# The third product of a routed expert as three fp32r products, its matrix's parts formed on three engines

## The edit

`down` becomes `thrice` as well: twelve fp32r matmuls of 128x512 instead of four in fp32. That needs a high and a low part of w2 and of the turned activations. ScalarE rounds and VectorE subtracts the first half of w2 (128x1024 each) and the activations; GpSimd does both steps for the second half, between its gather and its scatter, as soon as `down` of the block before has finished. There is one buffer for the parts of w2. The raw w2 now has three buffers in place of four, which are free once both halves are split, and the order of work on ScalarE and VectorE is rearranged: the turned activations are taken between the two halves of the next block's w1 and w3. The shared expert's w2 gets a place of its own, and the gate rows of the end are loaded behind the loop.

```diff
-    w2r = mem.at(M_R + 12288, RING, 2 * D)
+    w2r = mem.at(M_R + 12288, RAW, 2 * D)
     w13s = mem.at(M_R + 12288, 2, KT, FE)
-    SH = RING - 1
+    w2s = mem.at(M_SC + 2048, 2, D)
...
-        sp.dma_start(w2_at(SH), I["w_s2"][0].rearrange("(f p) n -> p f n", p=P)).then_inc(s_shw, 16)
+        sp.dma_start(w2s, I["w_s2"][0].rearrange("(f p) n -> p f n", p=P)).then_inc(s_shw, 16)
...
+    w2Hi, w2Lo = (halves(n, mem_at + 4 * o, 2, D) for n, o in (("e_w2hi", M_SC + 2048), ("e_w2lo", M_OA)))
+    gHi, gLo = (halves(n, mem_at + 4 * o, 2, P) for n, o in (("e_ghi", B0 + 512), ("e_glo", M_SC + 8192)))
     xHi, xLo = halves("e_xhi", wkvb_at, KT, P), halves("e_xlo", wkvb_at + 4 * 1024, KT, P)
...
-                if RING <= e - 2 < NE:
-                    sp.wait_ge(se["y"], blocks_to(e - 2 - RING))
+                if RAW <= e - 2 < NE:
+                    read = blocks_to(e - 2 - RAW)
+                    sp.wait_ge(se["l2V"], read)
+                    sp.wait_ge(se["l2P"], read)
                     load_w2(sp, e - 2)
...
+            for a in range(2):
+                sp.dma_start(g2b[:, a, :], S["mod_rows"][a:a + 1, 3 * D:4 * D].to_broadcast([P, D])).then_inc(s_g2, 16)
...
+                def second_w2():
+                    m = n - 1
+                    expert = entry(pool, EXPERT1, m, 1, NE)
+                    slot = entry(pool, SLOT, m, 0, RAW - 1)
+                    pool.wait_ge(s_rdy2, expert)
+                    if first and m == 0:
+                        pool.wait_ge(sh["y"], NT)
+                    else:
+                        pool.wait_ge(se["y"], m)
+                    pool.tensor_copy(w2Hi[:, 1, :], raw_w2(slot, 1)).then_inc(se["p2"], 1)
+                    pool.wait_ge(se["p2"], m + 1)
+                    hold(pool, 2)
+                    pool.tensor_tensor(w2Lo[:, 1, :], raw_w2(slot, 1), w2Hi[:, 1, :].bitcast(F32), ALU.subtract)\
+                        .then_inc(se["l2P"], 1)
+
                 due(pool, guard(-1), gather)
+                due(pool, guard(1), second_w2)
                 due(pool, guard(3), scatter)
...
                 def down():
-                    slot = entry(pe, SLOT2, n - 2, 0, RING - 1)
                     pe.wait_ge(se["te"], n - 1)
+                    pe.wait_ge(se["tl"], n - 1)
                     if not (isinstance(n, int) and n == 2):
                         pe.wait_ge(se["ye"], n - 2)
-                    for c in range(2):
-                        for f in range(2):
-                            rows_ = w2r[:, bass.ds(slot, 1), f * D + c * 512:f * D + (c + 1) * 512]
-                            mm = pe.matmul(pY[:, c * 512:(c + 1) * 512], gT[:, f, :],
-                                           rows_.rearrange("p o w -> p (o w)"), start=(f == 0), stop=(f == 1))
+                    for f in range(2):
+                        pe.wait_ge(se["l2P" if f else "l2V"], n - 1)
+                        for c in range(2):
+                            cols_ = slice(c * 512, (c + 1) * 512)
+                            mm = thrice(pY[:, cols_], gHi[:, f, :], gLo[:, f, :], w2Hi[:, f, cols_], w2Lo[:, f, cols_],
+                                        f == 0, f == 1)
                     mm.then_inc(se["y"], 1)
...
-                def next_w13():
-                    expert = entry(act, EXPERT1, n + 1, 1, NE)
-                    slot = entry(act, SLOT13, n + 1, 0, RAW - 1)
-                    if not (isinstance(n, int) and n == 0):
-                        act.wait_ge(se["u"], n)
-                    else:
-                        act.wait_ge(s_acc, 16 * NT)
-                    act.wait_ge(s_rdy13, expert)
-                    for a in range(2):
-                        round_w13(act, slot, (u + 1) % 2, a)
+                def next_w13(a):
+                    slot = entry(act, SLOT, n + 1, 0, RAW - 1)
+                    if a == 0:
+                        expert = entry(act, EXPERT1, n + 1, 1, NE)
+                        if not (isinstance(n, int) and n == 0):
+                            act.wait_ge(se["u"], n)
+                        else:
+                            act.wait_ge(s_acc, 16 * NT)
+                        act.wait_ge(s_rdy13, expert)
+                    round_w13(act, slot, (u + 1) % 2, a)
+
+                def first_w2():
+                    slot = entry(act, SLOT, n - 1, 0, RAW - 1)
+                    act.activation(w2Hi[:, 0, :], raw_w2(slot, 0), ACT.Copy).then_inc(se["h2"], 1)
...
-                    act.activation(gT.rearrange("p f t -> p (f t)"), pG[:, 0:256], ACT.Copy).then_inc(se["te"], 1)
+                    act.activation(gHi[:, :, :].rearrange("p f t -> p (f t)"), pG[:, 0:256], ACT.Copy)\
+                       .then_inc(se["te"], 1)
 
...
                 due(act, guard(0), take_x)
-                due(act, guard(-1), next_w13)
+                due(act, guard(-1), lambda: next_w13(0))
+                due(act, guard(1), take_g)
+                due(act, guard(-1), lambda: next_w13(1))
+                due(act, guard(1), first_w2)
                 due(act, guard(2), take_y)
-                due(act, guard(1), take_g)
                 due(act, guard(0), silu)
...
+                def low_g():
+                    dve.wait_ge(se["te"], n)
+                    dve.tensor_tensor(gLo[:, :, :].rearrange("p f t -> p (f t)"), pG[:, 0:256],
+                                      gHi[:, :, :].rearrange("p f t -> p (f t)").bitcast(F32), ALU.subtract)\
+                       .then_inc(se["tl"], 1)
+
+                def first_w2():
+                    slot = entry(dve, SLOT, n - 1, 0, RAW - 1)
+                    dve.wait_ge(se["h2"], n)
+                    dve.tensor_tensor(w2Lo[:, 0, :], raw_w2(slot, 0), w2Hi[:, 0, :].bitcast(F32), ALU.subtract)\
+                       .then_inc(se["l2V"], 1)
...
-                due(dve, guard(-1), next_w13)
+                due(dve, guard(-1), lambda: next_w13(0))
+                due(dve, guard(1), low_g)
+                due(dve, guard(-1), lambda: next_w13(1))
+                due(dve, guard(1), first_w2)
                 due(dve, guard(0), product)
```

More of the change, by code:

```diff
@@ L1654, in build @@
     gs, rank, m8, wsum = rsc[:, 384:392], rsc[:, 392:400], rsc[:, 400:408], rsc[:, 408:409]
-    cst = sb("cst", [P, 128 + 128 + 64 + 64 + 1 + 64 + 64 + 64 + 64])
+    cst = sb("cst", [P, 128 + 128 + 64 + 64 + 1 + 64 + 64 + 64])
     tri, ones = cst[:, 0:128], cst[:, 128:256]
@@ L1659, in build @@
     triX, triI = cst[0:NE, 385:449], cst[0:NE, 449:513]
-    step13, step2 = cst[:, 513:577], cst[:, 577:641]
+    step13 = cst[:, 513:577]
     recs = mem.at(M_SC + 8192, NT * TOPK, 2).bitcast(I32)
@@ L1675, in w2_at @@
     def w2_at(e):
-        return mem.at(M_R + 12288 + 2048 * (e % RING), 2, D)
+        return mem.at(M_R + 12288 + 2048 * (e % RAW), 2, D)
     s_cst = sem("s_cst")
@@ L1932, in route_vector @@
         select(dve, NT - 2)
-    g2b = modb[:, 0:2, :]
+    g2b = mem.at(M_R + 10240, 2, D)
     ysh = mem.at(M_OA + 2048, NT, D)
@@ L1943, in build @@
     omask = mem.at(M_OB + 2048, NE)
[L1944 to L1947, removed]
+    ecol, scol, icol, oblk, rcol = (small[:, 4 + n:5 + n] for n in range(5))
+    pCnt, pEnd, pList = bank(6)[0:NE, 0:1], bank(5)[:, 0:NE], bank(4)[0:1, 0:3 * P]
+    order = cst[0:1, 0:3 * P].bitcast(I32)
+    pend = cst[0:1, 3 * P:3 * P + NE].bitcast(I32)
     nblk = sb("nblk", [1, 1], I32)
@@ L1958, in build @@
     s_w13 = [sem(f"s_w13_{u}") for u in range(RAW)]
-    s_w2 = [sem(f"s_w2_{u}") for u in range(RING)]
+    s_w2 = [sem(f"s_w2_{u}") for u in range(RAW)]
+    s_g2 = sem("s_g2")
     w13_src = [I[n][0].rearrange("e (p k) n -> p e k n", k=KT) for n in ("w_e1", "w_e3")]
@@ L1967, in load_w2 @@
     def load_w2(sp, e):
-        sp.dma_start(w2_at(e), w2_src[:, e]).then_inc(s_w2[e % RING], 16)
+        sp.dma_start(w2_at(e), w2_src[:, e]).then_inc(s_w2[e % RAW], 16)
     def entry(eng, table, n, low, high):
         return eng.value_load(order[0:1, bass.ds(n + P * table, 1)], min_val=low, max_val=high)
-    ID, EXPERT1, SLOT13, SLOT2 = range(4)
+    ID, EXPERT1, SLOT = range(3)
     xg = [mem.at(B0 + 768 + 1024 * b, D) for b in range(2)]
@@ L1985, in build @@
     wLo13 = [halves(f"e_wlo13_{b}", mem_at + 4 * o, 2, KT, FE) for b, o in enumerate((M_R + 20480, M_OA + 6144))]
+    w2Hi, w2Lo = (halves(n, mem_at + 4 * o, 2, D) for n, o in (("e_w2hi", M_SC + 2048), ("e_w2lo", M_OA)))
+    gHi, gLo = (halves(n, mem_at + 4 * o, 2, P) for n, o in (("e_ghi", B0 + 512), ("e_glo", M_SC + 8192)))
     xHi, xLo = halves("e_xhi", wkvb_at, KT, P), halves("e_xlo", wkvb_at + 4 * 1024, KT, P)
-    held = sb("held", [1, 2])
+    held = sb("held", [1, 3])
     gi = [sb(f"gi{b}", [P, 1], I32) for b in range(2)]
     si = [sb(f"si{b}", [P, 1], I32) for b in range(2)]
-    names = ("gi", "si", "Tx", "xh", "xl", "h13", "l13", "u", "sl", "g", "Th", "te", "y", "ye", "z")
+    names = ("gi", "si", "Tx", "xh", "xl", "h13", "l13", "u", "sl", "g", "Th", "te", "tl", "h2", "l2V", "p2", "l2P", "y", "ye", "z")
```

(35 more changed lines are left out.)

## The program it belongs to

```python
scores = sigmoid(h @ w_router)                 # h: 640 tokens x 1024, 64 experts
idx, w = grouped_top_8(scores + router_bias)   # weights normalised, times 2.5
# the token rows are put in order of their expert, in blocks of 128 rows of one expert
def swiglu(x, w1, w3, w2):                     # w1, w3: 1024 x 256, w2: 256 x 1024
    return (silu(x @ w1) * (x @ w3)) @ w2
yd = [swiglu(xb, w_e1[e], w_e3[e], w_e2[e]) for xb, e in blocks]
routed = segment_sum(yd * wd, tokens)
out = x + g2 * (routed + swiglu(h, w_s1, w_s3, w_s2))
```

## Baseline

| what | before |
|---|---|
| time, median of 3 runs | 1664.03 us |
| the profiled execution's time | 1666.16 us |
| its span | 1664.4 us, granted clock 0.98 |
| TensorE matmuls busy | 1541.4 us (93%) |
| VectorE busy | 1018.1 us (61%) |
| ScalarE busy | 731.6 us (44%) |
| GpSimd busy | 683.7 us (41%) |
| DMA in the chain that ended last | 31%, of it the expert weights 30% |

### Its profile

The page is one execution under the profiler, slowest core; times in us unless marked ns, Lnnn a source line. Parts: engine busy times, 40 slices in busy tenths (PEclk is TensorE's granted clock), DMA queues, the critical chain, the costliest instruction groups (busy, mean ns, idle before and its releaser), DMA issues.

```text
span 1664.4 us, 25529 instructions
## 1 busy us (share of the span) xinstructions
PE 1541.4 (93%) x7727; PEld 1171.7 (70%) x7728; DVE 1018.1 (61%) x1610; ACT 731.6 (44%) x1083; POOL 683.7 (41%) x741
## 2 busy tenths in 40 slices
PE   7799788889989999989988999999999999999995
PEld 2688687778879999974544666666666666666662
DVE  2866688666667557544764666666656655665554
ACT  2523344334333232211224666666666566666550
POOL 1645276323214333410362445554546445544440
PEclk9999899989999999999999999999999999999997
DMA  9320100000016556436156879999999999999975
GB/s 331 108 101 3 38 1 1 1 1 1 1 26 178 152 145 227 136 116 221 39 217 229 321 255 329 314 351 341 333 329 360 339 327 340 343 331 328 343 257 204
DMA packets 126850, 333.71 MB, mean 200 GB/s; under 512 B 21156, under 2 KB 76584, under 8 KB 102056
## 3 DMA queue, kind: packets, MB, share of 16 engines
q1 hardware_dynamic: 104552, 288.09, 47.1%
q0 software_dynamic: 21440, 42.04, 10.3%
q10 hardware_dynamic: 784, 2.65, 0.4%
HBM read 316.54 MB, written 47.95 MB: 219 GB/s over the span
## 4 chain that ended last, share of the span: by engine, by line
DMA 31%; PE 19%; DVE 2%; SPq 1%; issue 1%; ACT 0%; ACTq 0%; DVEq 0%; POOL 0%; POOLq 0%
DMA mem<-in_w_e 30%; PE psum L1834 4%; PE psum L2317 3%; PE psum L1696 2%; PE psum L2298 2%; PE psum L2300 2%; PE psum L2299 2%; SPq L2224 1%; PE psum L2306 1%; PE psum L2056 1%; PE psum L2347 1%; DMA mem<-sums 0%; PE psum L1855 0%; DVE e_wlo L2420 0%; DMA sums<-mem_h,si 0%
## 5 line engine op out<-in xcount | busy, mean ns | idle before, releaser
L2420 DVE TENSOR_TENSOR e_wlo<-mem,e_whi 128x2048 fp32r<-128x2048 f32 x140 | 314.6, 2289 | 177.2 <-ACT e_whi L2012 177.0
L2012 ACT ACTIVATE e_whi<-mem 128x2048 fp32r (+1 forms) x140 | 260.5, 1908 | 108.2 <-SPq L2217 91.4
L2254 POOL TENSOR_TENSOR held<-nhalf 1x1 f32<-1x1 f32 x206 | 144.2, 700 | 297.7 <-ACT mem_h L2380 146.1
L2317 PE MATMUL psum<-mem 128*128 x560 | 253.4, 595 | 11.7 <-ACT mem L2388 11.6
L2298 PE MATMUL psum<-e_whi,e_xhi 128*128 128x512 f32 x560 | 228.1, 407 | 2.9 <-DVE e_xlo L2428 2.9
L2300 PE MATMUL psum<-e_wlo,e_xhi 128*128 128x512 f32 x560 | 222.1, 397 | 0.0
L2299 PE MATMUL psum<-e_whi,e_xlo 128*128 128x512 f32 x560 | 222.0, 396 | 0.0
L2317 PEld LDWEIGHTS psum<-mem 128*128 128x128 f32 x560 | 100.9, 190 | 115.6 <-issue 115.4
L1570 POOL TENSOR_TENSOR w_lo<-mem,w_hi 128x1024 fp32r<-128x1024 f32 x30 | 83.5, 2803 | 144.7 <-ACT w_hi L1507 144.7
L2298 PEld LDWEIGHTS psum<-e_whi,e_xhi 128*128 128x128 f32 x560 | 105.7, 189 | 25.7 <-issue 2.4
L2300 PEld LDWEIGHTS psum<-e_wlo,e_xhi 128*128 128x128 f32 x560 | 105.5, 188 | 25.6
(11 more groups left out here) (335 smaller groups left out, 3341.7 us busy)
## 6 DMA issues: line engine op xcount, KB each, us to landing
mem<-in_w_e SPq DMA_DIRECT2D x192, 1024.0 KB, 10.6
mem<-in_w_mod SPq DMA_DIRECT2D x24, 1024.0 KB, 11.1
mem<-in_w_in SPq DMA_DIRECT2D x16, 512.0 KB, 4.6
sums<-mem SPq DMA_DIRECT2D x10, 512.0 KB, 5.4
mem<-sums SPq DMA_DIRECT2D x10, 512.0 KB, 6.2
mem<-in_x_sample SPq DMA_DIRECT2D x8, 512.0 KB, 12.0
mem<-in_w_in SPq DMA_DIRECT2D x2, 2048.0 KB, 8.2
mem<-in_w_oa SPq DMA_DIRECT2D x8, 512.0 KB, 5.7
```

The costliest lines, as they stand in the source:

```text
L2012: act.activation(wHi13[b][:, a].rearrange("p k n -> p (k n)"), raw, ACT.Copy).then_inc(se["h13"], 1)
L2254: pool.tensor_tensor(held[:, c:c + 1], nhalf[0:1, 0:1], nhalf[0:1, 0:1], ALU.add)
L2317: mm = pe.matmul(pY[:, c * 512:(c + 1) * 512], gT[:, f, :], rows_.rearrange("p o w -> p (o w)"), start=(f == 0), stop=(f == 1))
L2420: dve.tensor_tensor(wLo13[b][:, a].rearrange("p k n -> p (k n)"), raw, wHi13[b][:, a].rearrange("p k n -> p (k n)").bitcast(F32), ALU.subt ...
```

## On the chip

The edit cost 15.0% of the run time.

The change makes the kernel slower: 1915.46 us (1913.84 to 1917.43, four runs) against 1664.93 us (four runs) for the kernel before, a ratio of 1.1501 with a 95% interval of 1.1477 to 1.1524. The profiled execution took 1917.06 us, its span 1915.3 us.

A forecast was written before the change was run, and what follows sets the result against it. GpSimd's queue was taken to bound the expert loop: 6.0 us plus 4.2 to 5 per block, taken as 10.8, 0.4 more than before, 27 us over 68 blocks, giving 1690 us (8 times in 10 between 1638 and 1745).

The forecast's parts named there:

- GpSimd is the narrow engine, and the kernel gets slower: Expert loop: GpSimd's queue, lengthened by its parts of w2, sets the block's pace; 1690 us predicted, chance of slower 0.56.
- the forecast loss: Expert loop: 0.4 us more per block than before, 27 us over 68 blocks.
- GpSimd's parts of w2 cost 4.2 to 5 us and its queue 10.2 to 11 us per block: GpSimd's expert loop: 6.0 us per block already there, plus subtraction (median 2.51), copy (1.1 to 1.5) and waits.
- Its 0.4 us more per block: Expert loop: a block was taken to last 10.8 us, 0.4 more than before, set by GpSimd's queue.
- ScalarE and VectorE have room: Expert loop: ScalarE's added copy (about 0.9 us) and VectorE's subtraction (1.1 us) fit, at 122.69 and 121.89 of 200 us busy.
- TensorE's block falls by 0.8 us, of which 0.5 or 35 us can be had: Third product: 2.8 us replaces 3.60; DMA share 0.95 leaves hardly over 0.5 us per block, 35 us over 70 blocks.
- the way to the other side: Expert loop: stalls fall into GpSimd's existing waits, its queue fits 9.8 us, DMA sets about 1640 us; chance of faster 0.35.

## Afterwards

### Why the prediction was wrong in size, point by point

**The main cause.** The change gave GpSimd a rounding and a subtraction of w2's second half per block (below: its parts of w2), and the kernel went from 1664.93 to 1915.46 us. The main cause is that GpSimd and VectorE block each other for whole instructions when VectorE's op has two inputs in SBUF. That lengthened GpSimd's work from 7.7 to 12.0 us per block, left its queue little room, and a block went from 10.29 to 13.96 us. When VectorE's weight subtractions took one input from PSUM instead (those of w1 and w3 in two halves), with nothing else changed, the kernel went from 1915.46 to 1739.62 us and GpSimd's longest rounding from 3,164 to 1,047 ns. What was left, 75 us, is the order in GpSimd's queue: with scatter and gather put ahead of the parts as well, it took 1664.93 us in one run. The Trainium skill states the clash in SBUF — State Buffer, section "Who interferes with whom": a VectorE instruction with two SBUF inputs contends with a GpSimd instruction that reads SBUF, one with at most one SBUF input and outside the two-port modes does not, and the contention is an exclusive lock. The trace agrees in both directions: GpSimd's hold of 0.18 us took 2.11 until VectorE's op had ended, and a VectorE subtraction of 1.2 us took 3.54 beside GpSimd's.

**GpSimd is the narrow engine, and the kernel gets slower: right.** With its half done by ScalarE and VectorE instead the kernel took 1667.81 us, equal to before within the interval (ratio 0.9995 to 1.0021). But the forecast loss was 27 us and the measured one 251, so the direction alone says little for the sum behind it.

**GpSimd's parts of w2 cost 4.2 to 5 us and its queue 10.2 to 11 us per block: the step that failed.** Rounding, hold and subtraction by themselves are 1.04, 0.18 and 2.41 us, 3.7 us with the gaps, so the estimate was even high for undisturbed ops (the rounding, put at 1.1 to 1.5 without a row for it, was 1.04). In the kernel they took 5.5 on the mean and up to 7.7, and the holds, the copies of indices and the gather's issue were stretched as well: GpSimd's ops added up to 12.0 us a block, of which 4.3 were stalls, and with issue gaps and waits (and less the overlap of its records) a block came to 13.96, not to 10.2 to 11. The prediction had the clue: a 1x1 hold of 1.75 us in the kernel before that ends 0.04 us after VectorE's subtraction. It said that GpSimd seems to stall behind VectorE's long ops, but it counted the 1.75 as the hold's own cost and left the stalls of the other ops unpriced, though VectorE spent 4.5 us a block in such subtractions and was being given another. Its 0.4 us more per block should have been 3.67.

**The waits behind the parts: missing from the sum.** Scatter and next gather are issued after the parts. Before, a gather went out as soon as TensorE had freed its buffer (the copies of indices ahead of it waited 30.8 us in all for the transposes, and none waits for them after the change); now it goes out one step of TensorE later, and the median landing times of scatter and gather in the kernel after, 10.7 and 9.6 us, come on top; they were much the same before (10.2 and 10.9). A block's parts wait for the product before; then come parts, scatter, gather and landing, and the chain closes over two blocks: between 1302 and 1360 us GpSimd is idle for 1.37, 0.23, 2.46, 0.27 and 2.95 us before the five roundings, and the longer times, in every other block, end with TensorE's product. With the clash gone, that order still cost 75 us (1739.62 against 1664.93 us with scatter and gather put ahead of the parts). The prediction looked at the sum of GpSimd's work alone and not at what the late work makes others wait for.

**ScalarE and VectorE have room: right.** They took even the second half too at an unchanged 10.28 us per block (gathers from 907.2 to 1595.9 us, by 67).

**TensorE's block falls by 0.8 us, of which 0.5 or 35 us can be had: wrong.** With lighter loads of w1 and w3, and ScalarE and VectorE doing all the parts, the saving against the kernel before with the same loads is 0.42 us per block (9.70 against 10.12 us) and the two kernels are 22 us apart. From start to start the fp32 product took 3.44 us (the 3.60 of its record runs into the next op) and the one in three 2.84, so 0.60 are saved there, and 0.18 are lost between the transposes and the product (0.87 us before, a median of 1.05 after). With full loads nothing of it is seen: the transfers already took the DMA engines to a share of 0.95, and with GpSimd's half done by ScalarE and VectorE that rose to 0.97, not to a shorter loop. So the way to the other side that the prediction named, about 1640 us at the DMA's pace, did not exist; with GpSimd's parts out of the way, by either means, the kernel stayed at 1665 to 1668 us.

### What to carry to other kernels

Before giving GpSimd work beside VectorE, list VectorE's instructions with two SBUF inputs in that stretch and add their time to GpSimd's queue, and the other way round; a tiny GpSimd op in the trace that ends just as a VectorE op ends shows the clash before the change is made. Work put ahead of a DMA in the issuing engine's queue delays its landing too: send off what others wait for first. And here a shorter TensorE block was worth nothing at a DMA share of 0.95 until the loads were shorter.

### What the hardware showed that was not expected

- Where VectorE reads one operand from PSUM, the two engines do not disturb each other: with the parts last in GpSimd's order besides, the 276 holds took 183 ns on the mean, against 763, although VectorE subtracted as many columns, and all 70 of GpSimd's own subtractions (2.35 to 2.42 us) ran beside VectorE's.
- The issue of an indirect gather on GpSimd is caught too. With all parts on ScalarE and VectorE its median went from 1.06 to 2.86 us, since it now meets VectorE's subtraction; the 25 issues beside no such subtraction stayed at 1.02 to 1.07 us. From that run's timeline:

```profile
1307.48 2.32 DVE L2451 TENSOR_TENSOR e_wlo<-mem,e_whi 128x2048 fp32r<-128x2048 f32 x1 [0.91 <-ACT e_whi L2015]
...
1308.16 2.57 POOL L2276 DMA_INDIRECT mem<-h,gi  x1 [0.51 <-issue]
```

VectorE's op ends at 1309.80 and the gather's issue 0.93 us later, at 1310.73. The section "Who interferes with whom" of SBUF — State Buffer in the Trainium skill infers that VectorE's `tensor_tensor`, which takes only the read interface of the shared ports, leaves descriptor generation alone; here the issue of an indirect DMA, which reads its index column from SBUF, is held up, and the measurement decides. Whether it is the read of the indices or the writing of descriptors that waits is not shown. It did not cost time in that run (1667.81 us).
- TensorE's clock follows. In the kernel after its granted clock in the stretch from 1200 to 1400 us is 0.87 where it was 1.00, and eight transposes after a wait of 2.2 us take 1.97 us, at a granted clock of 0.50 (1.2 GHz), instead of the 1.04 before at 1.00 (2.4 GHz). What share of the loss that is was not measured by itself.
